# Two transformer layers on eight cores: the input projection split into two passes, with other weight layouts and gate rows by DMA

**Trace summary.** How to read it: one execution, slowest core, us unless ns; L and a number is a source line. 1 busy time by engine, 2 the same in 40 slices (tenths; PEclk the granted TensorE clock), 3 DMA queues, 4 the chain that set the end, 5 groups by cost and what they waited for, 6 DMA issues and landing times.

```text
span 2856.4 us, 34638 instructions; the slowest of 8 cores (2837.4 to 2856.4 us)
## 1 busy us (share of the span) xinstructions
PE 2038.3 (71%) x10683; PEld 994.4 (35%) x10794; DVE 1123.2 (39%) x2197; ACT 1154.6 (40%) x2179; POOL 648.1 (23%) x570
## 2 busy tenths in 40 slices
PE   0259756656646668686999759666666578987998
PEld 0134422222313344333554324322222245543543
DVE  0153232223133555412993153222223257831971
ACT  1422354545554333222552322354645545521541
POOL 1132001020212333122442232001020233422432
PEclk9999877776877888797999869877776899989999
DMA  9623201010115878323552323201010276515652
GB/s 169 144 39 41 34 1 45 15 59 1 59 45 87 137 89 108 49 68 87 64 69 53 99 49 41 34 1 51 9 59 1 64 126 107 67 30 126 75 67 96
DMA packets 177603, 183.09 MB, mean 64 GB/s; under 512 B 9616, under 2 KB 149264, under 8 KB 177168
## 3 DMA queue, kind: packets, MB, share of 16 engines
q0 software_dynamic: 153952, 97.66, 25.9%
q1 hardware_dynamic: 23472, 83.21, 9.2%
HBM read 242.85 MB, written 35.65 MB: 97 GB/s over the span
## 4 chain that ended last, share of the span: by engine, by line
PE 53%; DVE 12%; ACT 11%; issue 10%; DMA 9%; POOL 4%; DVEq 0%; ACTq 0%; POOLq 0%; SPq 0%; another core or an unknown queue 0%
PE psf L590 51%; DVE BIG L932 5%; ACT BIG L763 4%; DMA BIG<-wada 3%; DMA XN<-wada 3%; ACT TMP L763 2%; POOL XT L1191 2%; DMA BIG<-wup 2%; ACT JUNK L763 2%; DVE TMP L932 2%; ACT HT L763 1%; DVE XN L928 1%; POOL STAT L1121 1%; ACT TMPB L763 1%; PE psf L618 1%
## 5 line engine op out<-in xcount | busy, mean ns | idle before, releaser
L590 PE MATMUL psf<-BIG 128*128 128x512 bf16 (+7 forms) x3514 | 866.6, 396 | 191.4 <-DVE TMP L932 60.3
L590 PE MATMUL psf<-HT,BIG 128*128 128x386 bf16 (+5 forms) x4937 | 933.8, 350 | 54.0 <-DMA BIG<-wup 46.3
L932 DVE SCALAR_TENSOR_TENSOR BIG<-psf,VEC,BIG 128x384 f32<-128x384 f32 (+3 forms) x968 | 587.8, 626 | 221.1 <-ACT BIG L763 178.8
L590 PEld LDWEIGHTS psf<-HT,BIG 128*128 128x128 bf16 x4960 | 494.5, 100 | 473.7 <-issue 103.9
L590 PEld LDWEIGHTS psf<-BIG 128*128 128x128 bf16 (+1 forms) x3590 | 349.3, 104 | 657.6 <-issue 392.4
L763 ACT ACTIVATE BIG<-psf,VEC 128x384 f32<-128x384 f32 (+2 forms) x484 | 284.9, 590 | 440.9 <-PE psf L590 434.4
L1121 POOL TENSOR_TENSOR STAT<-STAT,NHALF 128x1 f32<-128x1 f32 x138 | 76.0, 550 | 1247.5 <-DVE STAT L929 1247.3
L763 ACT ACTIVATE BIG<-psf 128x256 bf16<-128x256 f32 (+4 forms) x556 | 213.6, 431 | 294.6 <-PE psf L590 284.4
L1223 POOL TENSOR_TENSOR BIG<-BIG 128x1152 bf16<-128x1152 bf16 (+1 forms) x88 | 197.1, 2239 | 526.1 <-DVE BIG L932 436.8
L618 PE MATMUL psf<-IDENT,XN 128*128 128x128 bf16 x560 | 77.0, 276 | 196.0 <-DVE XN L928 164.6
L763 ACT ACTIVATE JUNK<-XT 128x1024 bf16<-128x1024 f32 x70 | 73.9, 1056 | 278.1 <-POOL XT L1191 217.2
(11 more groups left out here) (74 smaller groups left out, 1122.1 us busy)
## 6 DMA issues: line engine op xcount, KB each, us to landing
BIG<-wup POOLq DMA_DIRECT2D x88, 512.0 KB, 7.1
XT<-xs_scratch SPq DMA_DIRECT2D x54, 512.0 KB, 4.9
xs_scratch<-XT SPq DMA_DIRECT2D x52, 512.0 KB, 3.0
XT<-x SPq DMA_DIRECT2D x32, 512.0 KB, 4.4
BIG<-wada POOLq DMA_DIRECT2D x12, 1024.0 KB, 14.2
XN<-wada POOLq DMA_DIRECT2D x24, 512.0 KB, 9.2
BIG<-wdn POOLq DMA_DIRECT2D x4, 2816.0 KB, 28.2
out<-XT SPq DMA_DIRECT2D x16, 512.0 KB, 3.7
```

The costliest lines, as they stand in the source:

```text
L590: return pe.matmul(out, lhsT, rhs, start=start, stop=stop, skip_group_check=True)
L932: return dve.scalar_tensor_tensor(out=out, in0=in0, scalar=s, in1=in1, op0=op0, op1=op1)
```

**Old kernel.**

- median of 3 runs: 2868.08 us (2861.06 to 2972.26)
- the profiled execution's own time: 2858.27 us
- its span, slowest core: 2856.4 us (cores: 2837.4 to 2856.4)
- mean granted TensorE clock: 0.844
- busy: TensorE / VectorE / ScalarE / GpSimd: 2038.3 / 1123.2 / 1154.6 / 648.1 us
- chain of work that ended last: PE 53%, DVE 12%, ACT 11%, issue 10%, DMA 9%, POOL 4%
- TensorE's waits for VectorE's DIAGF (gate rows): 41.8 us, 62 times
- median time to landing: 1024 KB of wada / 512 KB of wada / 512 KB of wup: 14.2 / 9.2 / 7.1 us

**Computes.**

```python
for l in range(DEPTH):
    update_ctx = l < DEPTH - 1
    mod = jax.nn.silu(c) @ w_ada[l] + b_ada[l]          # 1024 x 6144
    sh1, sc1, gt1, sh2, sc2, gt2 = split(mod, 6)        # also modc from c_ctx
    h = rms_norm(x, g_pre_mix[l]) * (1.0 + sc1) + sh1   # also hc from ctx
    # token mixer
    q, k, v, cv, cgt, sb, scg, su = split(h @ w_in, SPLITS)     # widths 512,128,128,256 x 5
    q, k = apply_rope(q), apply_rope(k)
    a = window_attention(q, k, v, kc, vc, sink)         # band of 128, all context keys, a sink
    cf = silu(layer_norm(dwconv(cv * sigmoid(cgt), w_dw31) + b_dw, ...))
    s = sb * dwconv(scg * su, w_sc_dw3)
    y = concat([rms_norm(a, ga), rms_norm(cf, gc), rms_norm(s, gs)]) @ w_out
    x = x + gt1 * rms_norm(y, g_post_mix[l])
    # feed-forward
    h = rms_norm(x, g_pre_ffn[l]) * (1.0 + sc2) + sh2
    gate, val = split(dwconv(h @ w_up, w_dw3), 2)
    x = x + gt2 * rms_norm((silu(gate) * val) @ w_down, g_post_ffn[l])
```

**Patch.**

- The projection is made in two passes over the same weights: the first for groups 4, 0 and 1, ahead of the mixer, the second for groups 2 and 3. Weights are loaded in each pass, now in eight blocks of 256 columns. The second pass is taken step by step between attention of group 0 and the convolutions of groups 0 and 1. It uses two PSUM banks and, for its temporaries, the tile XN.
- In layer 0 only groups 4, 0 and 1 are normed ahead of the projection, with the first third of the modulation; the other eight blocks of the modulation and groups 2 and 3 are merged with the first pass. In layer 1 group 2 is merged with it. `setup` comes ahead of both.
- The gate rows are written to DRAM and read back as a broadcast over the partitions by DMA. The steps `grow` go away.
- All weights are laid out on the host so that what one partition gets in one load is contiguous.
- The output weights are loaded after the second pass, since they share memory with the projection's weights and the rotary table. The squares for the norms no longer go to a tile of their own.

```diff
-BLOCKS = [("qk", 0, 0, 2), ("qk", 2, 2, 2), ("qk", 4, 4, 1),
-          ("conf", 0, 5, 2), ("conf", 1, 7, 2), ("short", 0, 9, 3), ("short", 1, 12, 3), ("v", 0, 15, 1)]
+BLOCKS = [("kv", 4, 0), ("conf", 0, 2), ("conf", 1, 4), ("sb", 0, 6), ("short", 0, 8), ("short", 1, 10), ("qk", 0, 12), ("qk", 2, 14)]
...
     def ada(l):
         bw = 512 if l == 0 else 256
-        cpb = bw // 128
+        part = 16 // (bw // 128)
+        f = 0 if l == 0 else 6
         step("ada_head", l=l)
         for blk in range(6 * D // bw):
-            f_free = take("ps", 0 if l == 0 else 6, "modc", l, 1) if blk == 0 else None
-            step("ada_blk", l=l, blk=blk, bw=bw, f=0 if l == 0 else 6, f_free=f_free, n=6 * D // bw, part=16 // cpb)
+            f_free = None
+            if blk == 0:
+                f_free = take("ps", f, "modc", l, 0)
+            if blk == part:
+                f = 5 if l == 0 else 6
+                f_free = take("ps", f, "modc", l, 1)
+            step("ada_blk", l=l, blk=blk, bw=bw, f=f, f_free=f_free, n=6 * D // bw)
             yield
-            if blk == 16 // cpb - 1:
-                step("ada_part", l=l, part=0, f=0 if l == 0 else 6, blk=blk)
+            if blk == part - 1:
+                step("ada_part", l=l, part=0, f=f, blk=blk)
                 yield
-        step("ada_part", l=l, part=1, f=0 if l == 0 else 6, blk=6 * D // bw - 1)
+        step("ada_part", l=l, part=1, f=f, blk=6 * D // bw - 1)
         yield
 
-    def grows(w, l):
-        for r in range(2):
-            for k in range(8):
-                f = 1 + k // 4
-                f_free = take("ps", f, "gb", w, l, r, k // 4) if k % 4 == 0 else None
-                step("grow", sub=w, l=l, r=r, k=k, f=f, f_free=f_free, d_free=take("diagf", 0, "grow_mm", w, l, r, k),
-                     gb_free=post_of.get("post"))
+    def gates(w, l):
+        step("gates", sub=w, l=l, gb_free=post_of.get("post"))
 
     def norm_tile(u, t, gid):
...
-    def proj(l):
-        f6 = lambda *event: (lambda b: (b, take("ps", b, *event)))(turns("f", 6))
-
-        def load(bi):
-            step("win", l=l, bi=bi, w_free=freed.get(("win", bi % 2)))
+    def load_win(l, half, bi):
+        buf = turns("win", 2)
+        step("win", l=l, half=half, bi=bi, buf=buf, w_free=freed.get(("win", buf)))
+        return buf
+
+    def proj(l, half, bufs):
+
+
+        groups = [4, 0, 1] if half == 0 else [2, 3]
+        banks = (0, 1, 2, 3, 4) if half == 0 else (2, 3)
+
+        def bank(*event):
+            b = banks[turns("pb%d" % half, len(banks))]
+            return b, take("ps", b, *event)
+
+        def wide(*event):
+            if half == 0:
+                t = turns("t", 4)
+                return t, take("tmp", t, *event)
+            t = turns("tx", 3)
+            return 4 + t, take("xn", t, *event)
+
+        def narrow(*event):
+            if half == 0:
+                t = turns("tb", 3)
+                return t, take("tmpb", t, *event)
+            return 3, take("xn", 3, *event)
 
         def rot(it):
             n = it["n"]
-            f2, f2_free = f6("rotm", n, 1)
-            t1, t2 = turns("t", 4), turns("t", 4)
-            step("rot", f2=f2, f2_free=f2_free, t1=t1, t1_free=take("tmp", t1, "roped", it["l"], it["c"], it["g"]),
-                 t2=t2, t2_free=take("tmp", t2, "roped", it["l"], it["c"], it["g"]), **it)
-
-        load(0)
-        for bi, (kind, idx, ch0, nch) in enumerate(BLOCKS):
-            if bi + 1 < len(BLOCKS):
-                load(bi + 1)
-            buf = bi % 2
+            f2, f2_free = bank("rotm", n, 1)
+            t1, t1_free = wide("roped", it["l"], it["c"], it["g"])
+            t2, t2_free = wide("roped", it["l"], it["c"], it["g"])
+            step("rot", f2=f2, f2_free=f2_free, t1=t1, t1_free=t1_free, t2=t2, t2_free=t2_free, **it)
+
+        for bi, (kind, idx, ch0) in enumerate(BLOCKS):
+            if bi >= 1 and bi + 1 < len(BLOCKS):
+                bufs.append(load_win(l, half, bi + 1))
+            buf = bufs[bi]
             n = None
-            if kind == "v":
-                for i in range(NT):
-                    n = next_pj()
-                    f, f_free = f6("v_hi", l, i)
-                    step("v", l=l, bi=bi, i=i, n=n, f=f, f_free=f_free, buf=buf)
-            elif kind == "qk":
+            if kind in ("qk", "kv"):
                 pend = None
-                for ci in range(nch):
+                for ci in range(2 if kind == "qk" else 1):
                     c = idx + ci
-                    for g, (c0, N) in enumerate(COLTILES):
+                    for g in groups:
+                        c0, N = COLTILES[g]
                         if g == 4 and l == DEPTH - 1 and c != 4:
                             continue
                         n = next_pj()
-                        f, f_free = f6(*(("qkc", l, c) if g == 4 else ("rotm", n, 0)))
-                        it = dict(l=l, bi=bi, n=n, c=c, ci=ci, g=g, c0=c0, N=N, buf=buf, f=f)
+                        f, f_free = bank(*(("qkc", l, c) if g == 4 else ("rotm", n, 0)))
+                        it = dict(l=l, half=half, bi=bi, n=n, c=c, ci=ci, g=g, c0=c0, N=N, buf=buf, f=f)
                         if g == 4:
                             step("qk", f_free=f_free, tb=None, **it)
+                            yield
                             continue
-                        tb = turns("tb", 3)
-                        it["tb"] = tb
-                        step("qk", f_free=f_free, tb_free=take("tmpb", tb, "rot", n), **it)
+                        if pend is not None and half == 1:
+                            rot(pend)
+                            pend = None
+                        it["tb"], tb_free = narrow("rot", n)
+                        step("qk", f_free=f_free, tb_free=tb_free, **it)
                         if pend is not None:
                             rot(pend)
                         pend = it
+                        if half == 1:
+                            yield
+                            rot(pend)
+                            pend = None
+                        yield
                 if pend is not None:
                     rot(pend)
-            else:
-                for g, (c0, N) in enumerate(COLTILES):
+                    yield
+            if kind == "kv":
+                for i in [i for g in groups for i in GROUPS[g]]:
+                    n = next_pj()
+                    f, f_free = bank("v_hi", l, i)
+                    step("v", l=l, half=half, bi=bi, i=i, n=n, f=f, f_free=f_free, buf=buf)
+                    if i % 2 == 1:
+                        yield
+            if kind in ("conf", "short", "sb"):
+                for g in groups:
+                    c0, N = COLTILES[g]
                     if g == 4 and l == DEPTH - 1:
                         continue
-                    ns = [next_pj() for _ in range(nch)]
+                    ns = [next_pj() for _ in range(2)]
                     n = ns[-1]
-                    ends = [("uc", l, idx, g), ("sig", n)] if kind == "conf" else [("sbs", n), ("pp", l, idx, g), ("su", n)]
-                    fs, frees = [], []
-                    for e in ends:
-                        f, f_free = f6(*e)
-                        fs.append(f)
-                        frees.append(f_free)
-                    t1 = turns("t", 4)
-                    step(kind, l=l, bi=bi, ns=ns, n=n, idx=idx, g=g, c0=c0, N=N, buf=buf, fs=fs, frees=frees,
-                         t1=t1, t1_free=take("tmp", t1, *(("uc", l, idx, g) if kind == "conf" else ("pp", l, idx, g))))
+                    ends = {"conf": [("uc", l, idx, g), ("sig", n)], "sb": [("sbs", ns[0]), ("sbs", ns[1])],
+                            "short": [("pp", l, idx, g), ("su", n)]}[kind]
+                    held = [bank(*e) for e in ends]
+                    t1, t1_free = (None, None) if kind == "sb" else wide(*ends[0])
+                    step(kind, l=l, half=half, bi=bi, ns=ns, n=n, idx=idx, g=g, c0=c0, N=N, buf=buf,
+                         fs=[h[0] for h in held], frees=[h[1] for h in held], t1=t1, t1_free=t1_free)
+                    yield
             take("win", buf, "pj", n)
...
-    def mixer(l, nT):
-        merged([conf_short(l, 0)])
-        merged([attn(l, 0), conf_short(l, 1)])
+    def mixer(l, nT, second):
+        balanced([(attn(l, 0), 40), (chained(conf_short(l, 0), conf_short(l, 1)), 60), (second, 50)])
+        step("wout_ld", l=l, w_free=[freed.get(("win", b)) for b in range(2)] + [("roped", l, 3, 3)])
         for T in range(nT):
...
         nT = 5 if l < DEPTH - 1 else 4
         if l == 0:
-            mg = ada(0)
-            for _ in range(5):
-                next(mg)
-            merged([mg, premix(0, [0, 1, 2, 3, 4])])
+            rest_of_ada = ada(0)
+            next(rest_of_ada)
+            step("setup", l=0)
+            for _ in range(4):
+                next(rest_of_ada)
+            bufs = [load_win(l, 0, bi) for bi in range(2)]
```

(145 more changed lines are left out.)

81 lines of the change are left out of this document (29 added, 52 removed).

**Effect.** Change in run time: -3.3%.

The changed kernel is faster, by far less than forecast: ratio to the kernel before 0.9674, 95% interval 0.9609 to 0.974. The profiled execution took 2773.95 us after 2858.27, with a span of 2772.4 us after 2856.4.

What follows compares the result with a forecast made beforehand. TensorE was taken to set the end, partly by waiting at layer heads and in the first mixer stage. 127 + 73 + 42 + 28 - 14 = 256 us off 2868 gave 2612; predicted 2610, 8 in 10 between 2530 and 2695.

Steps and rivals of the forecast that it cites:

- The start of the projection: Head of each layer: layer 0's first pass starts at 100 us, 101 us earlier; layer 1 saves 47 of 82 us.
- The first pass: Layer 0's projection: 1280 of 2304 columns take about 80 us, with the remaining modulation between.
- The overlap in the mixer stage: Second pass's 60 us of matmuls in the 120 us stage: 150 us together; 136 + 120 becomes 230, 26 less per layer.
- The clock: No term of the sum; the prediction only noted a granted clock of 0.68 in layer 0's old mixer stage.
- a DMA off the path: Gate matmuls ahead of the two down projections, 21 us each, are replaced by this DMA: 42 us gained.
- The layout: Larger packets return half of TensorE's 57.6 us wait for layer 1's modulation weights: 28 us gained.
- The late output weights: Output weights load only after the second pass: a charge of 7 us a layer, 14 us in all.
- the forecast 73 us: Layer 1's gain: 47 us ahead of its projection plus 26 us from the overlap.

**Why the prediction was right in direction and wrong in size.**

The forecast was 2610 us, a gain of 256 us. The two executions of the changed kernel that the ratio compares took 2768.5 and 2774.0 us; between the profiled executions the gain was 84 us. What was gained is the earlier start of the projection (101 us in layer 0, 37 in layer 1), the removed gate matmuls and the new layout (23 us by its own run). Most of it was lost again behind the start. The main cause is the step that failed: overlap was counted where there is none. The second pass, put beside attention and convolutions, made the stretch behind the first pass longer by 57 us in layer 0 (with the gate store out of the way) and by 61 in layer 1, about the whole of its 60 us, where 30 us had been forecast in each: 58 us of the 172 that are missing. Next come the new store of the gate values, which stood in the way of the weights (50 us), and the first pass of layer 0 (38 us).

**The start of the projection: right in layer 0.** I said that the first pass would begin 101 us earlier, because it needs a third of the modulation and ten tiles. Its first matmul stands at 88.8 us and stood at 190.0, which is 101 us. (I had taken 201 us, the edge of a stretch that I had read, for the old start.) In layer 1, I took 47 us off the time between layer 0's last down projection and the first projection matmul; it went from 62 to 24 us, 37 less.

**The first pass: too short in layer 0.** I took 80 us for it. From 88.8 us it took 118, after 133 us for the whole projection before. TensorE was busy for 93 of these 118 us. The other 25 are mostly waits for the modulation's weights (12.6 us), for the projection's weights, for VectorE and for the transposes merged into it: work that stood ahead of the projection now stands inside it, in TensorE's fixed order. In layer 1, which has no modulation to compute there, and with the gate store out of the way, the first pass took 78 us. But there the whole projection had taken only 123 us before, and I had counted on the 136 us that I read in layer 0.

**The overlap in the mixer stage: the step that failed.** I argued that the stage's idle time (58 of 120 us) would hold the second pass's 60 us of matmuls, less some waits, and so took 150 us for both. Without the disturbance of the gate store, TensorE was idle in layer 0 (core 4) for 59.3 us of the stage interleaved, 61.1 us with the second pass finished first, and 61.3 us in the kernel before without any second pass. Interleaved against one after the other the stage took 209.1 and 212.4 us in layer 0, and in layer 1, from the issue of the gate store to the first residual addition, 277.5 and 280.7 us: the overlap is worth 3 us in each layer, where I had counted 26. TensorE's waits (us in total, times, longest) show where the idle time stayed. In the kernel before, core 0, they were these in the mixer stage:

```profile
PE psf L590 <- ACT TMPB L763: 46.3, 11, 11.2
PE psf L590 <- DVE TMPB L1006: 6.5, 2, 5.1
```

In the changed kernel, the same view of the mixed stage, 241 to 427 us:

```profile
PE psf L624 <- ACT TMPB L786: 33.1, 11, 7.4
...
PE psf L624 <- DVE BIG L938: 9.9, 6, 2.8
```

(The wait of 22.8 us for weights stands between these two lines.) The eleven waits for ScalarE at the norms are together 13 us shorter, and the second pass has brought 10 us for VectorE's BIG, which is the step that empties its banks. Even the 13 us are mostly not its work; a likely reason is that attention too now stands beside both convolutions instead of one, which no run shows alone. With the second pass finished first, this wait of the whole stage on core 4 is

```profile
PE psf L613 <- ACT TMPB L775: 38.5, 16, 7.4
```

and with the second pass between the steps (the gate store in rows in both) it is 33.9 us. So the second pass filled 5 us there and brought 10. How such a wait comes about is seen in layer 1 (start, length, instruction, idle time before it):

```profile
1765.70 0.60 ACT L786 ACTIVATE XN<-psf 128x512 f32<-128x512 f32 x1 [4.24 <-PE psf L624]
...
1766.40 0.69 DVE L938 TENSOR_TENSOR BIG<-psf,XN 128x512 bf16<-128x512 f32 x1 [5.47 <-ACT XN L786]
...
1767.24 3.61 PE L624 MATMUL psf<-HT,BIG 128*128 128x512 bf16 x16 [0.61 <-DVE BIG L938]
```

Two groups of eight matmuls fill both banks, ScalarE reads one, VectorE multiplies, and only then does TensorE start the next pair, 0.15 us later. With the second pass finished first, on five banks, TensorE had no such wait in that stretch; banks and place were changed together there, so which of the two removed it is not shown. Idle time in this stage was thus no room that other work could use as it came. I treated it as a sum, where it is a row of waits in a fixed order, each of which only the steps just ahead of it can shorten.

**The clock: a term that I put at nothing.** The old projection ran at a granted clock of 1.00. Split up, between waits, its matmuls in layer 0 ran in stretches at 0.79 to 0.93, and the 733 that the trace has of them were busy for 149.5 us, after 128.5 us for 732. This is not a loss beside those above but a part of their lengths. Nor does it come from the interleaving: with the second pass finished first TensorE was busy for 152.6 us of the stage (core 4), interleaved for 148.7.

**The gate rows, "a DMA off the path": wrong.** The matmuls did go, but of the 42 us that they took ahead of the two down projections 11 came back, as the wait for the last product behind which they had stood grew from 10.8 to 21.8 us. And the DMA lay on the path in both layers: the store of 16 KB in pieces of 4 bytes took 32.8 us, the weight loads landed behind it, and TensorE waited 22.8 us for them in layer 0 and 18.3 us in layer 1. With the store in rows of 128 bytes it landed in 2.2 us and the span fell from 2772.4 to 2722.5 us, 50 us. I had seen the store in the diff and priced it at nothing, because nobody needs the gate rows for another 200 us; what was needed were the DMA engines.

**The layout: right in the sum.** I counted 28 us, all of it in the wait for layer 1's modulation weights. With the old layout put back, the kernel took 23 us longer, 16 of them in this wait; the rest was shared by other weights.

**The late output weights: an item too many.** I charged 14 us. No wait of TensorE's for them is in the trace: in layer 0 they were asked for at 385 us, when the second pass had ended, and landed within 16 us, before the stage was over.

**Open.** In layer 1 only 3 of the forecast 73 us came. The steps above account for about all of the rest: 10 us at the start, 18 for the wait behind the store, 13 because the old projection was that much shorter than I had taken, 31 for the overlap. What stays open is how much of the overlap's failure is due to the two banks. Whether more banks for the second pass would turn the stage's idle time into work was not tried: attention and convolutions hold the other six. A better order of the steps does bring something: with attention and the second pass only at the norms the span was 2696.0 us after 2722.5, the stage in layer 0 8 us shorter and the same stretch in layer 1 15 us.

**What to carry to other kernels.**

Before a stage's idle time is sold to other work, list the waits that make it up, ask which steps would stand just ahead of each of them in the engine's order, and count the waits that the new work has itself; eleven waits of 4 us took far less filler here than 58 us of idle time suggested. A DMA that nobody is waiting for still occupies the DMA engines: look at its pieces, not at its bytes, and at what is issued within its time. Where work is removed, look at what it stood in front of. And take a stage's beginning and end from the first and last instruction of its work, not from the edge of a row: here the two differed by 11 and 14 us.

**What the runs showed of the hardware.**

- A store of 16 KB took 31.6 us as 4096 pieces of 4 bytes and 1.4 us as 128 rows of 128 bytes (first store of the trace, issue to issue of the load that waits for it). Meanwhile a 512 KB load of another queue that else takes 5.3 us needed 29.4 us, and the one behind it 34.4.
- The same 690 or 691 matmuls of layer 0's stage kept TensorE of core 4 busy for 152.6, 148.7, 144.4 and 142.7 us in four orders of the same work, at mean granted clocks of 0.78, 0.83, 0.87 and 0.87, the mean of stretches at 1.2 and at 2.4 GHz. The idle time differed less, 61.1, 59.3, 57.0 and 58.3 us. Where attention and the second pass stood at the norms instead of at even distances, the stage on this core was 7 us shorter in layer 0, 6 of them busy time at the higher clock.
